# Half of a power table, a scan, a join and its entries move from VectorE to GpSimd in an eight-core encoder block

## The chip, the cores and the metric

The kernel runs on the 8 NeuronCores of one Trainium2 chip, each core on 64 of the 512 tokens. The metric is the device time in microseconds (us) of the slowest core. Cores 0 to 3 are one die, cores 4 to 7 the other. No core writes to another one; each reads all weights for itself.

The engines are named as in the profile: PE is TensorE, DVE is VectorE, ACT is ScalarE, POOL is GpSimd, and SP is the queue that issues nearly all DMAs.

## What is computed

```python
h = rms_norm(x, norm1_g); proj = h @ w_in          # -> u, q, k, v, two gates
# S5 mixer: a diagonal complex state space, 64 groups of 64 states, 16 channels each
x_re, x_im = bb_re . u, bb_im . u                  # inputs of the states
h_t = a * h_(t-1) + x_t                            # associative_scan over the sequence
y = c_re . h_re - c_im . h_im + d_skip * u
y_a = gelu(y) * sigmoid(gelu(y) @ w_glu + b_glu)
y_b = sink_window_attention(q, k, v, sinks)        # window of 128, chunks of 64
merged = gate_a * (y_a @ w_a) + gate_b * (y_b @ w_b)
x = x + merged @ w_o
x = x + (silu(h2 @ w_gate) * (h2 @ w_up)) @ w_down # h2 = rms_norm(x, norm2_g), width 5632
return rms_norm(x, normf_g)
```

All is float32. x has the shape (1, 512, 2048).

## The kernel before

**Weights.** Each core streams all weights through a ring of up to 19 places in SBUF, in units of 1 MB (128 partitions x 2048 floats). SP issues the units in one fixed order. `load(u)` first waits until PE has finished the unit that lay in the same place (`units_done`, line 364 ff.), then issues the DMA at L390. Since SP is one queue, a unit whose place is not free holds all later ones. From unit 54 on (`CLOSE`, the first of job `a0`), a unit also waits until the unit three before it has arrived (L388), so that at most three are under way.

**Jobs.** A dense product is cut into jobs of 512 output columns for two halves of the partitions: `q0`, `g0` to `g3` (the gates), `b0`, `b1`, `l0`, `a0`, `a1`, `o0`, `o1`, then the feed-forward jobs `F0` to `F10` and the last ones. `g1:2-3` is the third quarter of job g1: 16 matmuls of 128x512 (L1001) on two units. When it ends, its two places are free and two later units may start.

**Order.** The list `ORDER` is read by every engine: each does its own part of each step, in the order of the list, with semaphores between them. Between the quarters of the g and b jobs stand the small steps of the state space and of the attention:

- `power1` (DVE): the powers a^1 to a^128 of the second 16 group pairs, by seven doublings (`double`, L345 to L348) in the tile `power`. The first table is made earlier.
- `tab0` to `tab7` (PE L1131, ACT L577): transposes of four group pairs of `power` into `v_t`.
- `past0` to `past7` (PE L1145, DVE L771 to L776): the product of the past tokens with `v_t`, into PSUM bank `side3`. DVE reads it, multiplies by `bb` and sums into `past`. The next past step of PE waits for DVE's read (`past_seen`).
- `bu0` to `bu7` (POOL L458, PE L1120, ACT L563): the block-diagonal `u_bd`, its product with `b_t`, and the eviction into `own`.
- `spread1` (POOL L435, L438): copies of powers into `a_dup`.
- `scan0`, `scan1` (DVE, `complex_add`, L156 to L159): seven steps of the scan in each of 8 pieces of 8 tokens, for the first and second half of the groups.
- `join`, `entry` (DVE): the state on entry to the 64 tokens, then to each of the 8 pieces. `fix` adds the entries to `own`.
- `scores`, `exps`, `probs`, `values`: the attention. `y0`, `y1` (PE L1191): the output product of the two halves.

POOL makes `u_bd` for a bu step only when it comes to that step in its own queue. DVE does scan, join, entry and fix of both halves.

## Time and profile before

| | us |
|---|---|
| median of 3 runs (lowest, highest) | 724.04 (723.8, 724.71) |
| the profiled execution, its own time | 730.18 |
| its span on the slowest core (core 6) | 728.4 |
| spans of the eight cores | 720.7 to 728.4 |

Busy time on core 6: PE 602.2 us (83%), DVE 200.9 us (28%), ACT 107.5 us (15%), POOL 22.7 us (3%). The DMA engines moved 236.65 MB at a mean of 325 GB/s.

A busy share is the part of the span in which an engine had an instruction in work. The DMA share is the mean busy share of the core's 16 DMA engines. A latency is the time from a DMA's issue on SP to its landing: if several units are queued it contains the waiting behind them, so a long latency means a deep queue.

### The profile page before, as it was taken

To read this page: it belongs to the slowest core of one execution; us is meant where nothing else is said; L and a number is where in the kernel's file an instruction comes from. 1 tells how busy PE (TensorE), PEld (TensorE's weight loads), DVE (VectorE), ACT (ScalarE), POOL (GpSimd) and SP (SyncE) were. 2 spreads that over 40 slices of the span, in tenths; PEclk is the share of its full clock that TensorE was granted. 3 is DMA by queue.
4 is the path that set the end of the run, shared out by engine and by line. 5 is a ranking of instruction groups with operands and counts; after the bars stand their busy time and mean duration, and the time that the engine had idled before them with its cause. 6 is when DMAs were issued, how large, how long until landed. Compare 5 with 4: busy or idle time off the path is not lost.

```text
span 728.4 us, 7766 instructions; the slowest of 8 cores (720.7 to 728.4 us)
## 1 busy us (share of the span) xinstructions
PE 602.2 (83%) x3173; PEld 281.9 (39%) x3173; DVE 200.9 (28%) x421; ACT 107.5 (15%) x196; POOL 22.7 (3%) x35
## 2 busy tenths in 40 slices
PE   9999999999979288998987787777787777878664
PEld 7888847534434123332242222222222222224332
DVE  4987411599999711000000000000000000000001
ACT  5544441242121000011010000000000000001000
POOL 0000003032010000000000000000000000000000
PEclk9999999999989789887787778979777888788999
DMA  8999999999997999999999999999999999999995
GB/s 226 283 262 338 342 345 319 337 338 343 341 328 260 321 315 322 339 343 338 345 338 337 339 343 342 338 340 338 343 344 328 336 344 340 348 341 327 338 336 170
DMA packets 44754, 236.65 MB, mean 325 GB/s; under 512 B 6416, under 2 KB 15760, under 8 KB 17840
## 3 DMA queue, kind: packets, MB, share of 16 engines
q1 hardware_dynamic: 43648, 233.85, 96.1%
q10 hardware_dynamic: 864, 1.72, 0.7%
q0 software_dynamic: 208, 0.59, 0.4%
q8 instruction: 25, 0.41, 0.2%
q14 instruction: 9, 0.07, 0.0%
HBM read 235.56 MB, written 0.52 MB: 324 GB/s over the span
## 4 chain that ended last, share of the span: by engine, by line
DMA 54%; PE 30%; DVE 13%; issue 1%; ACT 1%; SPq 0%; DVEq 0%
DMA ring<-w_d 19%; DMA ring<-w_U 17%; DMA ring<-w_G 17%; PE acc L1001 14%; PE side L979 6%; DVE tmp L156 3%; PE turn L979 3%; PE acc L979 3%; DVE own L157 2%; DVE own L159 2%; PE side L1145 1%; DVE power L345 1%; DVE b_tmp L346 1%; DMA w_raw<-w_u 1%; PE side L1131 1%
## 5 line engine op out<-in xcount | busy, mean ns | idle before, releaser
L1001 PE MATMUL acc<-ring,xg 128*64 128x512 f32 x1024 | 272.7, 683 | 53.5 <-DMA ring<-w_U 52.2
L1001 PEld LDWEIGHTS acc<-ring,xg 128*64 128x64 f32 x1024 | 84.9, 153 | 219.8 <-issue 218.6
L944 DVE SCALAR_TENSOR_TENSOR s_c<-s_b,turn 128x256 f32<-128x256 f32 x11 | 4.6, 421 | 237.8 <-ACT s_b L637 237.8
L1001 PE MATMUL acc<-ring,m_t 128*64 128x512 f32 x176 | 49.8, 720 | 15.4 <-DMA ring<-w_d 13.9
L1005 PE MATMUL acc<-ring,m_t 128*64 128x256 f32 x352 | 44.5, 399 | 20.0 <-DMA ring<-w_d 19.8
L1005 PEld LDWEIGHTS acc<-ring,m_t 128*64 128x64 f32 x352 | 25.1, 141 | 38.7 <-DMA ring<-w_d 26.3
L1001 PEld LDWEIGHTS acc<-ring,m_t 128*64 128x64 f32 x176 | 15.5, 159 | 48.9 <-issue 47.2
L1001 PE MATMUL acc<-ring,mrg 128*64 128x512 f32 x128 | 33.0, 681 | 1.5 <-DVE mrg L934 1.5
L906 DVE SCALAR_TENSOR_TENSOR g_sb<-acc,resid 128x256 f32<-128x256 f32 (+1 forms) x3 | 1.5, 514 | 116.8 <-PE acc L1001 63.9
L546 ACT ACTIVATE g_sb<-acc,col 128x512 f32<-128x512 f32 x11 | 7.6, 686 | 159.8 <-PE acc L1001 158.1
L696 DVE TENSOR_TENSOR w_low<-w_raw,wk_hi 128x1024 fp32r<-128x1024 f32 x16 | 19.6, 1225 | 17.9 <-ACT wk_hi L496 15.7
L1225 PEld LDWEIGHTS turn<-ident,g_sb 128*128 128x128 f32 x100 | 11.1, 146 | 25.6 <-issue 17.9
L1225 PE MATMUL turn<-ident,g_sb 128*128 128x128 f32 x100 | 17.7, 302 | 3.4 <-ACT g_sb L546 2.9
L979 PE MATMUL side<-w_low,xk_hi 128*128 128x512 f32 x64 | 20.2, 391 | 0.1
L979 PE MATMUL side<-wk_hi,xk_hi 128*128 128x512 f32 x64 | 20.1, 391 | 0.0
L979 PE MATMUL side<-wk_hi,x_low 128*128 128x512 f32 x64 | 20.0, 389 | 0.0
L1001 PEld LDWEIGHTS acc<-ring,mrg 128*64 128x64 f32 x128 | 10.1, 153 | 22.7 <-issue 21.0
L1001 PE MATMUL acc<-ring,ya 128*64 128x512 f32 x64 | 15.9, 654 | 2.2 <-DVE ya L926 2.2
L496 ACT ACTIVATE wk_hi<-w_raw 128x1024 fp32r<-128x1024 f32 x15 | 15.7, 1049 | 5.8 <-DMA w_raw<-w_u 5.8
L488 ACT ACTIVATE xk_hi<-x_raw,vecs 128x512 fp32r<-128x512 f32 x16 | 11.6, 722 | 33.1 <-PE side L979 33.0
L1001 PE MATMUL acc<-ring,yb 128*64 128x512 f32 x64 | 14.4, 597 | 0.7 <-ACT yb L600 0.7
L156 DVE TENSOR_TENSOR tmp<-tmp,a_dup 128x512 f32<-128x512 f32 (+1 forms) x30 | 14.2, 473 | 0.9
(224 smaller groups left out, 545.8 us busy)
## 6 DMA issues: line engine op xcount, KB each, us to landing
ring<-w_G SPq DMA_DIRECT2D x44, 1024.0 KB, 9.2
ring<-w_U SPq DMA_DIRECT2D x44, 1024.0 KB, 9.1
ring<-w_d SPq DMA_DIRECT2D x43, 1024.0 KB, 9.2
ring<-w_g SPq DMA_DIRECT2D x32, 1024.0 KB, 18.8
ring<-w_o SPq DMA_DIRECT2D x16, 1024.0 KB, 9.6
ring<-w_q SPq DMA_DIRECT2D x8, 1024.0 KB, 20.2
ring<-w_b SPq DMA_DIRECT2D x8, 1024.0 KB, 23.4
ring<-w_a SPq DMA_DIRECT2D x8, 1024.0 KB, 9.3
```

The lines of the kernel that those rows point to most:

```text
L156: mine(v.tensor_tensor(t, prev.unsqueeze(2).to_broadcast(shape), a.unsqueeze(1).to_broadcast(shape), ALU.mult))
L157: mine(v.tensor_tensor(into, cur, t[:, :, 0], ALU.add))
L159: return v.tensor_tensor(by_part, by_part, t[:, :, 1].rearrange("p n (r g) -> p n r g", r=2)[:, :, ::-1, :], ALU.add)
L345: mine.count(v.tensor_tensor(power[:, gs, :, new], power[:, gs, :, old], a_re, ALU.mult))
L488: run(xk_hi[k % 2][:, :], x_of(x_raw, k), ACT.Copy, scale=vecs[:, k:k + 1]).then_inc(xhi_ready, 1)
L496: run(w_hi, w_of(w_raw, k), ACT.Copy).then_inc(whi_ready, 1)
L546: run(g_sb[nb % 2][:, :], acc[nb % 2][:, :], ACT.Copy, scale=scale).then_inc(g_ready, 1)
L696: v.tensor_tensor(w_of(w_low, k), w_of(w_raw, k), wk_hi[k % 2][:, :].bitcast(F32).rearrange("p (c n) -> p c n", n=P), ALU.subtract).then_i ...
L979: return mm(u_bank[i][:, :], x, w, start=start, stop=stop)
L1001: ins = mm(acc[nb % 2][rows, :], still[job[0]][:, k, :], k_tiles(ring[PLACE[us[e]]], NB)[:, j, :], **flags)
L1005: ins = mm(acc[nb % 2][rows, 0:NB // 2], still[job[0]][:, k, :], w, **flags)
L1225: ins = flip(turned_into[:, i], g_sb[nb % 2][:, P * i:P * i + P], ident[:, :])
```

## The change

`ORDER` is written anew between `power1` and `l0`; POOL takes over work of the second half. Lines of the program after the change have other numbers: L771 is L828 there, L1001 is L1041.

- Power table 1: POOL makes the group pairs 0 to 7 of the second table at the step `tab1` (44 doubling instructions), DVE the pairs 8 to 15 at `power1`. PE waits for POOL's half (`power_low`) before tab4 and tab5, for DVE's half before tab6 and tab7.
- The second half's scan (now 14 pieces of three instructions), join and entries run on POOL, with a scratch tile `p_pool` of its own. DVE's `fix1` waits for `entry1_ready`.
- `u_bd` for bu0 and bu1 is made on POOL at the step `kv`, ahead of the table.
- The sign change of `c_pad` moves from POOL to ACT.
- bu0 to bu7, tab4 to tab7 and past4 to past7 stand earlier, among g1 and g2. `scan1` stands ahead of g2.

```diff
-         "g0:3-4", "past3", "b_turn", "power1", "g1:0-1", "turn g0", "bu0", "bu1", "g1:1-2", "bu2", "bu3",
-         "g1:2-3", "bu4", "bu5", "scan0 1-4", "g1:3-4", "bu6", "bu7", "spread1", "scan0 4-8", "join0", "g2:0-1", "turn g1",
-         "tab4", "g2:1-2", "past4", "tab5", "entry0", "g2:2-3", "past5", "tab6", "fix0 0-2", "g2:3-4", "past6", "tab7", "bias",
...
+         "g0:3-4", "past3", "b_turn", "power1", "bu0", "bu1", "g1:0-1", "turn g0", "bu2", "bu3", "g1:1-2", "tab4", "scan0 1-4", "bu4", "bu5",
+         "g1:2-3", "past4", "tab5", "scan0 4-8", "bu6", "bu7", "spread1", "g1:3-4", "past5", "tab6", "join0", "entry0", "scan1", "g2:0-1",
+         "turn g1", "past6", "tab7", "bias", "g2:1-2", "past7", "join1", "entry1", "fix0 0-2", "g2:2-3", "scores", "exps", "fix0 2-4", "g2:3-4",
+         "g3:0-1", "turn g2", "fix0 4-8", "probs", "g3:1-2", "skip", "values", "yb", "g3:2-4", "y0", "fix1 0-4", "b0:0-1", "turn g3", "b0:1-2",
...
@@ gpsimd
+                elif step == "tab1":
+                    pool.wait_ge(tab_done, 4)
+                    pool.wait_ge(dup_ready, 8)
+                    m = HP // 2
+                    mine(v.tensor_copy(power[:, 0:m, :, POS - 2], lam[:, 8:10, HP:HP + m].rearrange("p r g -> p g r")))
+                    for n in (1, 2, 4, 8, 16, 32, 64):
+                        wide = min(m, P // n)
+                        for g0 in range(0, m, wide):
+                            double(v, mine, p_pool, n, g0, g0 + wide)
+                    v.memset(col[:, 2:3], 0.0).then_inc(power_low, 1)
...
+                elif step == "scan1":
+                    pool.wait_ge(own_in, 8)
+                    pool.wait_ge(dup_ready, 16)
...
+                    for s in range(1, L):
+                        for m in (0, MO // 2):
+                            ms = slice(m, m + MO // 2)
+                            mine(complex_add(v, mine, own[1][:, s, ms], own[1][:, s - 1, ms], a_dup[:, 1, 0], MO // 2, by_four))
+                elif step == "join1":
+                    pool.wait_ge(past_ready, 8)
+                    join(v, mine, 1, p_pool)
+                elif step == "entry1":
+                    enter(v, mine, 1, p_pool, entry1_ready)
@@ vector
-                    for n in (1, 2, 4, 8, 16, 32):
-                        double(v, mine, b_tmp, n, 0, HP)
-                    for g0 in (0, HP // 2):
-                        double(v, mine, b_tmp, 64, g0, g0 + HP // 2)
+                    for n in (1, 2, 4, 8, 16, 32):
+                        double(v, mine, tmp, n, HP // 2, HP)
+                    for g0 in (HP // 2, HP * 3 // 4):
+                        double(v, mine, tmp, 64, g0, g0 + HP // 4)
@@ tensor
-                    pe.wait_ge(power_ready, 1 + ct // 4)
+                    pe.wait_ge(*((power_ready, 1) if ct < 4 else (power_low, 1) if ct < 6 else (power_ready, 2)))
```

PE's queue, from the transposes of `bb` (L1107 before, L1147 after) on. The rows on `ring` are the stream of weights (eight rows for each quarter, two shown), those on `u_bd` the bu steps, those on `power` a tab step, those on `u_past` a past step. Before:

```order
L1107 MATMUL side<-ident,bb 64x64 x32
L1001 MATMUL acc<-ring_51,xg 64x512
...
L1225 MATMUL turn<-ident,g_sb_133 128x2x64 x4
L1120 MATMUL side<-u_bd_139,b_t 64x256 x4
L1120 MATMUL side<-u_bd_140,b_t 64x256 x4
L1001 MATMUL acc<-ring_53,xg 64x512
...
L1120 MATMUL side<-u_bd_139,b_t 64x256 x4
L1120 MATMUL side<-u_bd_140,b_t 64x256 x4
L1001 MATMUL acc<-ring_55,xg 64x512
```

After:

```order
L1147 MATMUL side<-ident,bb 64x64 x32
L1160 MATMUL side<-u_bd_139,b_t 64x256 x4
L1160 MATMUL side<-u_bd_140,b_t 64x256 x4
L1041 MATMUL acc<-ring_51,xg 64x512
...
L1041 MATMUL acc<-ring_53,xg 64x512
...
L1171 MATMUL side<-ident,power 128x128 x8
L1160 MATMUL side<-u_bd_139,b_t 64x256 x4
L1160 MATMUL side<-u_bd_140,b_t 64x256 x4
L1041 MATMUL acc<-ring_55,xg 64x512
...
L1185 MATMUL side<-u_past_125,v_t 64x64 x16
L1171 MATMUL side<-ident,power 128x128 x8
```

One pair of bu products now stands ahead of g1's first quarter, and tab4 ahead of its third; past4, tab5 and bu6, bu7 stand ahead of its fourth.

DVE's queue where PE waits for its reads of `side3`. `prods<-side` are the reads of a past step, the rows on `past` and `a_dup` are join0, those of 128x64 and 128x32 entry0. Before, where join0 ends, the read of past4 and then entry0 and the read of past5:

```order
L806 TENSOR_TENSOR tmp<-tmp 128x32
L771 TENSOR_TENSOR prods<-side,bb 128x32x16
...
L776 TENSOR_REDUCE past<-prods 128x32
L156 TENSOR_TENSOR tmp<-tmp,a_dup 128x64
...
L771 TENSOR_TENSOR prods<-side,bb 128x32x16
```

After, from the sum of past5 to the read of past6:

```order
L833 TENSOR_REDUCE past<-prods 128x32
L365 TENSOR_TENSOR tmp<-past,a_dup 128x64
...
L367 TENSOR_TENSOR tmp<-tmp 128x32
L155 TENSOR_TENSOR tmp<-tmp,a_dup 128x64
...
L828 TENSOR_TENSOR prods<-side,bb 128x32x16
```

join0 and entry0, 30 small instructions, now stand together between two past steps, while PE's past steps are further ahead in its own queue.

POOL's queue after the change, from the two early `u_bd` to the third one. It shows the table between them:

```order
L468 TENSOR_TENSOR u_bd_139<-u_turned,mask 128x256
L468 TENSOR_TENSOR u_bd_140<-u_turned,mask 128x256
L488 COPY power<-lam 128x16
...
L345 TENSOR_TENSOR power<-power 128x4x64
L346 TENSOR_TENSOR p_pool<-power 128x256
L347 TENSOR_TENSOR power<-power,p_pool 128x2x64
L348 TENSOR_TENSOR power<-power,p_pool 128x2x64
L493 MEMSET col 128x1
L468 TENSOR_TENSOR u_bd_139<-u_turned,mask 128x256
```

Before, the third `u_bd` followed the second directly; now 46 instructions stand between.

## Rows read from the trace of the kernel before

**Rows 1.** The page: busy tenths of the DMA engines in 40 slices of the span.
```profile
DMA  8999999999997999999999999999999999999995
```
**Rows 2.** The view of the cores: span, mean granted clock.
```profile
core 0: 726.5 us, clock 0.877
...
core 4: 720.7 us, clock 0.881
...
core 6: 728.4 us, clock 0.880
```
**Rows 3.** Stretches of cores 0, 4, 6: length, engines' busy time, clock, DMA share, GB/s.
```profile
160.00:180.00 20.00, 20.00 (x98) 7.75 (x96) 18.48 (x37) 6.36 (x12) 6.68 (x10) 0.81 0.90 295
...
160.00:180.00 20.00, 20.00 (x144) 9.27 (x144) 18.87 (x38) 7.10 (x14) 7.39 (x10) 1.00 0.99 338
...
220.00:240.00 20.00, 17.15 (x134) 7.18 (x128) 18.18 (x54) 1.21 (x2) 0.00 (x0) 1.00 0.80 269
```
**Rows 4.** Timeline of PE on core 4: start, length, line, tiles, count.
```profile
145.00 3.65 PE L1001 MATMUL acc<-ring,xg 128*64 128x512 f32 x16
...
156.51 3.65 PE L1001 MATMUL acc<-ring,xg 128*64 128x512 f32 x16
160.09 1.94 PE L1120 MATMUL side<-u_bd,b_t 64*64 64x256 f32 x16
...
175.95 1.10 PE L1145 MATMUL side<-u_past,v_t 128*64 128x64 f32 x32
176.98 1.09 PE L1131 MATMUL side<-ident,power 128*128 128x128 f32 x8
...
181.49 1.10 PE L1145 MATMUL side<-u_past,v_t 128*64 128x64 f32 x32
```
**Rows 5.** The same on core 0, whose granted clock is lower there.
```profile
162.75 2.33 PE L1120 MATMUL side<-u_bd,b_t 64*64 64x256 f32 x16
```
**Rows 6.** Latency: w_g issued 155-180 (cores 4, 0); w_b (cores 4, 0; core 4 182-184).
```profile
DMA to landing us min/median/max: 9.2/11.4/14.0
...
DMA to landing us min/median/max: 5.4/8.0/10.5
...
DMA to landing us min/median/max: 12.2/16.9/21.5
...
DMA to landing us min/median/max: 7.2/10.6/15.1
...
DMA to landing us min/median/max: 13.2/15.1/17.0
```
**Rows 7.** POOL: pairs of u_bd (core 6, core 4), and its group of spread instructions.
```profile
126.21 1.17 POOL L458 TENSOR_TENSOR u_bd<-u_turned,mask 128x256 f32<-128x256 f32 x2
...
155.81 2.27 POOL L458 TENSOR_TENSOR u_bd<-u_turned,mask 128x256 f32<-128x256 f32 x2 [3.76 <-PE side L1120]
...
L435 POOL TENSOR_SCALAR a_dup<-power 128x128 f32<-128x128 f32 x8 | 6.5, 811 | 1.5 <-DVE col L789 1.4
```
**Rows 8.** Timeline of DVE on core 6, from the end of past3 to past5.
```profile
144.50 1.22 DVE L776 TENSOR_REDUCE past<-prods 128x32 f32<-128x1024 f32 x1
...
153.50 1.22 DVE L346 TENSOR_TENSOR b_tmp<-power 128x1024 f32<-128x1024 f32 x1
...
157.52 1.63 DVE L346 TENSOR_TENSOR b_tmp<-power 128x1024 f32<-128x1024 f32 x1
...
164.95 0.15 DVE L789 COPY col<-vecs 128x1 f32<-128x1 f32 x1
...
176.94 0.27 DVE L804 TENSOR_TENSOR tmp<-past,a_dup 128x64 f32<-128x64 f32 x1
...
179.34 0.69 DVE L771 TENSOR_TENSOR prods<-side,bb 128x512 f32<-128x512 f32 x1
...
181.86 0.22 DVE L156 TENSOR_TENSOR tmp<-tmp,a_dup 128x64 f32<-128x64 f32 x1
...
186.84 0.69 DVE L771 TENSOR_TENSOR prods<-side,bb 128x512 f32<-128x512 f32 x1
```

More of the change, by code:

```diff
@@ L352, in scratch, with join, enter @@
             return (tmp if of is None else of)[:, 0:n * 4 * HP].rearrange("p (n q w) -> p n q w", q=2, w=2 * HP)
-        entry = tmp[:, 2 * TOK * MO - 2 * HP * MO:].rearrange("p (m w) -> p m w", w=2 * HP)
+        entry1 = at("entry1", [P, MO, 2 * HP], 172.5)
+        entry = (tmp[:, 2 * TOK * MO - 2 * HP * MO:].rearrange("p (m w) -> p m w", w=2 * HP), entry1)
+        def join(v, mine, h, scratch_):
+            tile = [past[:, HP * h:HP * h + HP, :, k].rearrange("p g r -> p r g") for k in range(QT)]
+            first = entry[h][:, 0, :].rearrange("p (r g) -> p r g", r=2)
+            t = scratch_[:, 0:4 * HP].rearrange("p (q r g) -> p q r g", q=2, r=2)
+            a = a_dup[:, h, 8].rearrange("p q (r g) -> p q r g", r=2)
+            for k in range(1, QT):
+                into = first if k == QT - 1 else tile[k]
+                mine(v.tensor_tensor(t, tile[k - 1].unsqueeze(1).to_broadcast([P, 2, 2, HP]), a, ALU.mult))
+                mine(v.tensor_tensor(into, tile[k], t[:, 0], ALU.add))
+                mine(v.tensor_tensor(into, into, t[:, 1, ::-1, :], ALU.add))
+        def enter(v, mine, h, scratch_, ready):
+            for m in range(MO - 1):
+                ins = complex_add(v, mine, own[h][:, L - 1, m:m + 1], entry[h][:, m:m + 1], a_dup[:, h, 7], 1,
+                                  scratch(1, scratch_), into=entry[h][:, m + 1:m + 2])
+                if m < MO - 2:
+                    mine(ins)
+            ins.then_inc(ready, 1)
         block = ctx.enter_context(nc.Block())
@@ L440, in spread, with own_rows @@
                                         sign, None, ALU.mult).then_inc(dup_ready, 1)
+            def own_rows(ct):
+                v.tensor_tensor(u_bd[ct % 2][:, :, :], u_turned[:, ct:ct + 1, :].to_broadcast([P, GT, TOK]),
+                                mask[:, :].unsqueeze(2).to_broadcast([P, GT, TOK]), ALU.mult).then_inc(bd_ready, 1)
             for step in ORDER:
@@ L449, in _ @@
                     spread(0)
+                    pool.wait_ge(ut_ready, 1)
+                    pool.wait_ge(mask_ready, 1)
+                    for ct in range(2):
+                        own_rows(ct)
+                elif step == "tab1":
[8 more added lines that the diff above has]
+                    v.memset(col[:, 2:3], 0.0).then_inc(power_low, 1)
@@ L450, in _ @@
                 elif step.startswith("bu"):
                     ct = int(step[-1])
-                    if ct == 0:
-                        pool.wait_ge(ut_ready, 1)
-                        pool.wait_ge(mask_ready, 1)
-                    elif ct >= 2:
+                    if ct >= 2:
                         pool.wait_ge(bu_done, ct - 1)
-                    v.tensor_tensor(u_bd[ct % 2][:, :, :], u_turned[:, ct:ct + 1, :].to_broadcast([P, GT, TOK]),
-                                    mask[:, :].unsqueeze(2).to_broadcast([P, GT, TOK]), ALU.mult).then_inc(bd_ready, 1)
+                        own_rows(ct)
@@ L597, in _ @@
                             ).then_inc(pt_ready, 1)
+                elif step == "skip":
+                    act.wait_ge(c_here, 16)
+                    run(c_pad[:, 1], c_pad[:, 1], ACT.Copy, scale=-1.0).then_inc(c_ready, 1)
                 elif step == "yb":
@@ new lines, in _ @@
+                elif step == "join0":
+                    dve.wait_ge(past_ready, 4)
+                    dve.wait_ge(dup_ready, 8)
+                    join(v, mine, 0, tmp)
+                elif kind == "scan0":
+                    dve.wait_ge(own_in, 4)
+                    dve.wait_ge(dup_ready, 8)
+                    for s in range(*map(int, rest.split("-"))):
+                        mine(complex_add(v, mine, own[0][:, s], own[0][:, s - 1], a_dup[:, 0, 0], MO, scratch(MO)))
+                elif step == "entry0":
+                    enter(v, mine, 0, tmp, entry_ready)
+                    dve.wait_ge(entry_ready, 1)
@@ L824, in _ @@
                 elif kind.startswith("fix"):
                     h = int(kind[-1])
+                    if h:
+                        dve.wait_ge(entry1_ready, 1)
                     for s in range(*map(int, rest.split("-"))):
-                        ins = complex_add(v, mine, own[h][:, s], entry, a_dup[:, h, s], MO, scratch(MO))
+                        ins = complex_add(v, mine, own[h][:, s], entry[h][:, :, :], a_dup[:, h, s], MO, scratch(MO))
                         if s < L - 1:
```

43 lines of the change are left out of this document (7 added, 36 removed), and 4 rows, old and new, of the table ORDER.

## The prediction, made before the changed kernel had run

> **What bounds the kernel now.** I read the page's DMA line first. The DMA engines are busy nine tenths or more in 37 of 40 slices [rows 1]; the exceptions are the start, the end and one slice near 220 us. So the kernel ends when 236.65 MB have passed, and an engine matters only where it keeps a weight unit from being issued. The chain of waits through DVE from 143 to 246 us looks like a bound, but while it ran the weights kept streaming: what DVE saves there does not shorten the stream.
>
> Second, I looked for DMA time that is lost, core by core [rows 2, 3]. In 160 to 180 us core 4 has a share of 0.99. Core 0 (core 1 is like it) has 0.90, so 2.0 us are lost; its clock is 0.81 there. Core 6 has 0.80 in 220 to 240, 4.0 us lost, a hole of that size that no other core shows. So the most a faster DVE can give back is 4 us on core 6, 2 us on core 0, and next to nothing on core 4.
>
> Third, the reverse: how much later may PE free a place before DMA runs dry? The latency tells it [rows 6]. On core 4 the units issued in 155 to 180 us land after 9.2 to 14.0 us, later ones (w_b) after 12.2 or more, so several are queued. On core 0 they land after 5.4 to 10.5 us, median 8.0, then 7.2 at least, with the engines already partly idle. I take 7.2 us as the floor: a unit issued with less queue ahead of it than that leaves the engines idle. Core 4's reserve is its latency less 7.2.
>
> **The change: PE's stream of weights.** All prices are for core 4 [rows 4]: a quarter 3.58 us (156.51 to 160.09), a pair of bu 1.9, a past step 1.03 (175.95 to 176.98), a tab step about the same. Nothing is added to PE; work is moved ahead of quarters. How much later each quarter ends is the work moved past it:
>
> - g1, first and second quarter: one bu pair, +1.9.
> - g1, third: bu pair and tab4, +2.9 (ends at 163.0 rather than 160.1).
> - g1, fourth: bu pair, tab4, past4, tab5, +5.0.
> - g2, first: tab4 to tab6, past4, past5, +5.1.
> - g2, second: tab4 to tab7 and past4 to past6 less the tab4 that stood there, +6.2.
> - g2, third: past7 and tab7, past5, past6, tab6 are new ahead of it, +5.1, if PE doesn't wait.
>
> Each end frees two places. Before, the pairs issued after these ends had latencies of 9.2 (third quarter of g1) rising to 12.2 (second of g2) and 13.2 (third of g2) [rows 6]. Less the shift this leaves 9.2 - 2.9 = 6.3, 12.2 - 6.2 = 6.0 and 13.2 - 5.1 = 8.1. The first two are under the floor, by up to 1.2 us. So core 4 loses about 1.2 us of DMA time by PE's new order alone, and nothing later gives it back: it is a stream without gaps.
>
> On core 0 the products take 2.33 rather than 1.94 us [rows 4, 5], 1.2 times as long, and its latencies stand at the floor. The largest shift, 6.2 x 1.2 = 7.4 us, is then lost nearly whole: 6.8 us.
>
> **POOL's half table.** It starts behind POOL's two u_bd, at 127.4 (126.21 + 1.17) [rows 7], when tab1 is about done too. It has 44 instructions and 6,096 elements per partition (48 n for the doubling of width n, and the widths 1 to 64 sum to 127). A 256-element product takes 0.58 us there [rows 7], 2.3 ns per element if nothing is fixed: 14 us is the lower bound. The spread instructions take 811 ns for 128 elements, 6.3 ns per element, but these have other strides: 38 us is the upper bound. I take 22 us, nearest to the product row as the same operation, with some 0.2 us of fixed cost and waiting for each of 44: the end is at 149.5. PE comes to bu2 at 145.0 + 1.9 + 3.6 + 0.6 = 151.1 [rows 4], and the third u_bd needs 0.6 to 1.2 us more. So I put the wait at 0 to 1, taken as 1 us on the fast cores. bu2 now stands behind the table in POOL's queue, and behind bu2 on PE stand all quarters: what the table is late, every core loses.
>
> **DVE.** Its table is 19.2 us now (144.50 + 1.22 = 145.7 to 164.95) [rows 8] and has half the elements after: half would be 9.6, and with its fixed part I take 11, to 156.7. Three scan steps of 1.65 (seven took from 165.0 to 176.94, some of them slowed) end at 161.6. DVE then waits for PE's past4, done at 164.0 on the fast cores. From there: past4 2.5 (179.34 to 181.86) to 166.6; four scan steps to 173.2; past5 to 175.7; join0 2.4 to 178.1; entry0 5.0 to 183.1; the read of past6, 1.4, to 184.5 [rows 8]. PE comes to past7 at 182.3 and must wait for that read, 2.2 us. So g2's third quarter ends 5.1 + 2.2 = 7.3 us later, and 13.2 - 7.3 = 5.9, or 1.3 us under the floor: no more than already lost, if DVE keeps its pace.
>
> **It won't keep it.** POOL and DVE slow each other: the same 1024-element product of DVE took 1.22 us alone and 1.63 beside an u_bd, and two u_bd took 2.27 us beside the table, 1.17 otherwise [rows 7, 8]. So one 256-element product of POOL costs DVE about 0.4 us. POOL's scan1 has 14 rounds of one such product and two of half size, so up to 0.8 us per round. It starts near 168.5, after bu7 and spread1. Until DVE reads past6, DVE has about 12 us of work with both inputs in SBUF (three scan steps, join0, entry0). A round takes POOL 1.5 us alone and perhaps 2.5 in contention. That is 5 to 7 rounds, 4 us; the bounds are 0 (a gap falls between them) and 7. I take 4. Then PE waits 6 us for past7, and the fast cores lose 1.3 + 4 + 1 = 6.3 us in all.
>
> Later, DVE comes to probs at 184.5 + 1.1 + 2.5 + 3.3 + 3.0 + 9.9 + 1.6 = 206 to 213 us, and PE, at 197.6 there, waits for it. Before it waited there too. The places of g3 come free some 10 to 14 us later, but their units had 16.9 us of latency at the median [rows 6], and the stream is itself 6 us late by then. This costs nothing more unless contention goes past 9 us. POOL's scan1, join1 and entries end at 200 to 215; fix1's last part waits for PE's turn b0 at about 238, so they are hidden.
>
> **The sum.** Core 0: 6.8, plus 1 for DVE and POOL, 726.5 + 7.8 = 734.3. A core at full clock whose span is near core 0's: +6.3, so 732 to 733. Core 6 has more queue, and loses little: 730. The slowest goes from 728.4 to 734.3, +5.9, and the profiled execution from 730.18 to 736. That execution was 6.1 us over the median of the runs; on the median I put the same difference: 724.0 + 5.9 = 730.
>
> **The rivals.**
>
> *POOL's table is late.* At 5 ns per element, between the two rows, it takes 30 us, ends at 158 and holds bu2 for 7 us. It decides from about 151 us on, microsecond for microsecond: 724 + 5.9 + 6 = 736. For it: the strides of `power`, and contention with DVE's own table from 145.6 on. Against: the product row. Chance 0.13.
>
> *The queue hides it.* If the floor is nearer 5.4 us, the least latency that core 0 shows, and contention is small, core 4 loses nothing. Core 0's largest shift then costs 5 us against the slowest core's 728.4, or less if its clock doesn't fall. The time is 724 to 727. Chance 0.20, of it 0.13 for a time within 0.2%.
>
> *Faster.* The hole of 4 us on core 6 closes, because places come free later and fewer units are queued at once, and with the clock up on cores 0 and 1 their 2 us come back too: DVE's chain up to y1 shortens and PE's wait for it with it. Price: -4 us, 720. It decides if the slowest core in the timed runs is one with such a hole and no core loses more than 2 us at g1 and g2. Against: the shifts above are arithmetic on instructions that are surely moved. Chance 0.09.
>
> *Full exclusion.* Each DVE operation waits out a whole POOL operation. In 12 us of work DVE has some 39 instructions, by 0.3 us each for POOL's, 12 us rather than 4: 724 + 5.9 + 7 = 737. The slowed rows speak for two thirds of that per operation (0.4 of 0.6 us), so it isn't far. Chance 0.06.
>
> The Trainium skill (SBUF — State Buffer, Who interferes with whom) says that a DVE instruction with two SBUF inputs contends with a GpSimd instruction that reads SBUF, and that whoever comes first keeps the shared port for its whole instruction. That is the last rival's rule. The rows agree that there is a cost, and show less than a whole instruction.
>
> **How the numbers follow.** The forecast has 0.52, the others 0.13, 0.20, 0.09 and 0.06. Below 722.6 lies 0.09, within 0.2% of 724.04 (722.6 to 725.5; about what a measurement of this kernel tells from none) 0.13, above it 0.78. The forecast's own range is 727 to 734. The range for 8 in 10 leaves out most of the faster rival and the far end of the slow ones: 723 to 737.
>
> **What would show it.** PE on core 4: g1's third quarter ends near 163 and g2's second near 182; a wait of PE at bu2 of 0 to 1 us, of about 6 us at past7 for DVE's read, and of 9 to 15 us at probs. The DMA share in 160 to 200 us falls to about 0.85 on all cores, and to 0.8 or less on cores with a clock of 0.81. POOL's table lasts 22 us, DVE's power table 11 to 13. I am wrong if the DMA share stays at 0.99 through 160 to 200 (then the queue was deeper than the latency suggests), or if PE stands at bu2 for several microseconds.

## The result, and the profile after

The first four executions of the changed kernel took 737.79, 747.38, 763.43 and 763.74 us (median 755.4), against 724.0 before: a ratio of 1.0255, interval 1.0142 to 1.0368. In three of them a pair of cores ran at a lower clock than the rest and was 12 to 30 us longer, as it also is in nine of 72 later executions of the kernel before (749 to 757 us), so this part is not put down to the change. A second measurement gave 740.08 against 726.23: **ratio 1.019, interval 1.0174 to 1.0207, or 13.8 us slower**. The forecast was 730, 5.9 us slower, with 727 to 734 as its own range and 723 to 737 as the wider one. The sign was right. The size was less than half of what was measured, and the time is outside both ranges.

The profiled execution took 737.79 us. Its page and two of its cores, against [rows 1, 2]:

```profile
DMA  8999979999789999999999999999999999999995
```
```profile
core 0: 735.2 us, clock 0.859
...
core 4: 736.0 us, clock 0.906
```

Slices 11 and 12, near 184 to 221 us, are at 7 and 8 now; they were at 9. Slice 6, near 92 to 110 us, is at 7 as well: in 80 to 120 us 2.0 us of transfer time are lost in the mean of the cores, 1.2 before. The run e4 below loses as much there (2.1 us) and is no slower than the kernel before, so the cost is looked for behind it. Core 4 is 15.3 us longer than in [rows 2]. Where the stream is lost shows in the stretches of core 4 (length, busy time of PE, PEld, DVE, ACT, POOL, granted clock, DMA share, GB/s), against [rows 3]:

```profile
160.00:180.00 20.00, 18.38 (x160) 9.11 (x156) 19.14 (x33) 7.44 (x15) 15.57 (x24) 1.00 0.93 290
180.00:200.00 20.00, 8.99 (x92) 5.26 (x94) 18.03 (x38) 1.09 (x2) 15.76 (x29) 0.71 0.78 260
200.00:220.00 20.00, 13.46 (x82) 5.44 (x78) 17.65 (x35) 4.46 (x19) 11.86 (x30) 0.84 0.89 267
220.00:240.00 20.00, 19.41 (x134) 8.83 (x136) 7.30 (x14) 3.44 (x5) 0.00 (x0) 0.85 0.98 306
```

The share was 0.99 in the first stretch before. Twenty times one less the share, summed, is 8.4 us of transfer time lost. All eight cores show it in the same places.

PE on core 4 (start, length, line, tiles, count, idle time before and what ended it), which answers to [rows 4]:

```profile
152.83 1.95 PE L1160 MATMUL side<-u_bd,b_t 64*64 64x256 f32 x16
...
161.19 3.65 PE L1041 MATMUL acc<-ring,xg 128*64 128x512 f32 x16
...
182.16 3.65 PE L1041 MATMUL acc<-ring,xg 128*64 128x512 f32 x16
196.77 1.98 PE L1185 MATMUL side<-u_past,v_t 128*64 128x64 f32 x32 [10.96 <-DVE prods L831]
198.50 5.39 PE L1041 MATMUL acc<-ring,xg 128*64 128x512 f32 x16
...
205.72 7.09 PE L1041 MATMUL acc<-ring,xg 128*64 128x512 f32 x32
213.05 0.66 PE L1265 MATMUL turn<-ident,g_sb 128*128 128x128 f32 x4 [0.25 <-ACT g_sb L600]
220.59 1.97 PE L1204 MATMUL side<-ident,prob 128*128 128x128 f32 x8 [6.88 <-DVE prob L891]
222.49 5.36 PE L1041 MATMUL acc<-ring,xg 128*64 128x512 f32 x16
```

bu2 starts without a wait (first row), so POOL's table is in time. PE waits 10.96 us at past7 for DVE's read of past6, then 6.88 at probs. After each wait the next quarter takes 5.4 us, not 3.65, and past7 itself 1.98, not 1.10: the granted clock of 180 to 200 us is 0.71. The three last quarters of g3 stand behind probs, where before they stood ahead of it.

DVE on core 4, against [rows 8]: the end of its table, past5, join0, two instructions of entry0, and the read of past6:

```profile
160.91 0.15 DVE L845 COPY col<-vecs 128x1 f32<-128x1 f32 x1
...
178.55 0.69 DVE L828 TENSOR_TENSOR prods<-side,bb 128x512 f32<-128x512 f32 x1
...
181.07 0.51 DVE L365 TENSOR_TENSOR tmp<-past,a_dup 128x64 f32<-128x64 f32 x1
...
186.09 0.36 DVE L155 TENSOR_TENSOR tmp<-tmp,a_dup 128x64 f32<-128x64 f32 x1
186.48 0.73 DVE L156 TENSOR_TENSOR tmp<-own,tmp 128x32 f32<-128x32 f32 x1
...
195.27 0.69 DVE L828 TENSOR_TENSOR prods<-side,bb 128x512 f32<-128x512 f32 x1
```

join0 takes 5.0 us (181.07 to 186.09) instead of 2.4, entry0 9.2 instead of 5.0. POOL on core 4: the start and the end of its half table, and the first, third and thirteenth of scan1's 14 rounds:

```profile
129.47 0.21 POOL L488 COPY power<-lam 128x16 f32<-128x16 f32 x1 [0.16 <-PE side L1171]
...
149.76 0.10 POOL L493 MEMSET col<- 128x1 f32 x1
...
169.92 0.73 POOL L155 TENSOR_TENSOR p_pool<-own,a_dup 128x256 f32<-128x256 f32 x1 [2.92 <-ACT own L617]
...
174.25 1.06 POOL L155 TENSOR_TENSOR p_pool<-own,a_dup 128x256 f32<-128x256 f32 x1
...
194.24 0.72 POOL L155 TENSOR_TENSOR p_pool<-own,a_dup 128x256 f32<-128x256 f32 x1
```

### The profile page after: what moved, and what is told of

It is laid out like the page before. It is cut to its first block, busy times and chain, and to the rows that moved or that the text cites. A ratio compares the mean times of both kernels' runs of the same rounds, so it can differ in the third digit from the quotient of the medians.

```text
span 736.0 us, 7833 instructions; the slowest of 8 cores (731.1 to 736.0 us)
## 1 busy us (share of the span) xinstructions
PE 590.4 (80%) x3173; PEld 279.3 (38%) x3173; DVE 187.0 (25%) x370; ACT 108.6 (15%) x197; POOL 73.4 (10%) x152
## 4 chain that ended last, share of the span: by engine, by line
DMA 68%; PE 21%; DVE 9%; issue 1%; SPq 0%; ACT 0%; DVEq 0%
DMA ring<-w_U 19%; DMA ring<-w_d 19%; DMA ring<-w_G 17%; DMA ring<-w_o 7%; PE side L1019 6%; PE acc L1041 5%; DMA ring<-w_a 4%; PE turn L1019 3%; PE acc L1019 3%; DVE tmp L155 2%; DMA ring<-w_l 1%; DVE own L156 1%; DVE own L158 1%; PE side L1185 1%; DMA w_raw<-w_u 1%
## 5 line engine op out<-in xcount | busy, mean ns | idle before, releaser
L1041 PE MATMUL acc<-ring,xg 128*64 128x512 f32 x1024 | 267.6, 672 | 56.6 <-DMA ring<-w_U 55.3
L1041 PEld LDWEIGHTS acc<-ring,xg 128*64 128x64 f32 x1024 | 84.1, 151 | 220.3 <-issue 219.1
L1041 PE MATMUL acc<-ring,m_t 128*64 128x512 f32 x176 | 45.2, 659 | 22.8 <-DMA ring<-w_d 21.4
L1045 PE MATMUL acc<-ring,m_t 128*64 128x256 f32 x352 | 42.6, 385 | 20.7 <-DMA ring<-w_d 20.7
L1045 PEld LDWEIGHTS acc<-ring,m_t 128*64 128x64 f32 x352 | 23.9, 136 | 38.5 <-DMA ring<-w_d 27.0
L1041 PEld LDWEIGHTS acc<-ring,m_t 128*64 128x64 f32 x176 | 14.9, 150 | 52.5 <-issue 50.7
L1041 PE MATMUL acc<-ring,mrg 128*64 128x512 f32 x128 | 33.1, 683 | 1.5 <-DVE mrg L974 1.5
L753 DVE TENSOR_TENSOR w_low<-w_raw,wk_hi 128x1024 fp32r<-128x1024 f32 x16 | 19.6, 1225 | 18.5 <-ACT wk_hi L550 15.8
L1185 PE MATMUL side<-u_past,v_t 128*64 128x64 f32 x256 | 9.8, 234 | 12.6 <-DVE prods L831 12.6
L1041 PEld LDWEIGHTS acc<-ring,mrg 128*64 128x64 f32 x128 | 10.0, 153 | 22.8 <-issue 21.1
L1041 PE MATMUL acc<-ring,ya 128*64 128x512 f32 x64 | 15.9, 654 | 2.2 <-DVE ya L966 2.2
L1185 PEld LDWEIGHTS side<-u_past,v_t 128*64 128x64 f32 x256 | 9.4, 149 | 16.7 <-issue 16.7
```

The source lines that it names most:

```text
L753: v.tensor_tensor(w_of(w_low, k), w_of(w_raw, k), wk_hi[k % 2][:, :].bitcast(F32).rearrange("p (c n) -> p c n", n=P), ALU.subtract).then_i ...
L1041: ins = mm(acc[nb % 2][rows, :], still[job[0]][:, k, :], k_tiles(ring[PLACE[us[e]]], NB)[:, j, :], **flags)
L1045: ins = mm(acc[nb % 2][rows, 0:NB // 2], still[job[0]][:, k, :], w, **flags)
L1185: ins = mm(out_[64 * h:64 * h + 64, n0:n0 + QT * GC], v_t[:, g, r, 64 * h:64 * h + 64], u_past[ct // 4][:, :, c0:c0 + GC], start=True, sto ...
```

## The experiments

All are edits of the changed kernel, but for e7, which is one of the kernel before. Each number is the ratio to the kernel before on the same chip. "Lost" is 20 us times one less the DMA share, as a mean of all eight cores in the profiled execution, in three stretches. The waits are PE's on core 4, at past7, at turn g2 and at probs. Besides, e7 waits 8.0 at tab4, and PE waits at past6 1.2 us before, 1.7 in e1, e3, e5, e10 and e11, and 3.9 in e4. The row of the kernel before is of the traced execution of 730.18 us, which is 4 to 6 us above its medians. e2 and e8 leave out arithmetic of the second half, so their output is not the reference's.

| run | waits, us | lost 160-180 | 180-200 | 200-240 | ratio (interval) |
|---|---|---|---|---|---|
| before | 0, 0, 5.3 | 0.5 | 0.1 | 0.7 | 1 |
| e1 the changed kernel | 11.0, 0.2, 7.0 | 2.4 | 4.7 | 4.2 | 1.019 (1.0174-1.0207) |
| e2 no scan, join, entries on POOL | 3.3, 0.2, 6.9 | 2.5 | 0 | 0 | 1.0032 (1.0018-1.0045) |
| e3 reads first | 0, 12.5, 6.5 | 2.6 | 0 | 8.6 | 1.0175 (1.0159-1.0192) |
| e4 old order, new split | 0, 0, 4.6 | 0.3 | 0 | 0.1 | 1.0014 (0.9999-1.0028) |
| e5 reads and probs first | 0, 0.6, 0.8 | 3.0 | 0 | 0 | 1.0019 (0.9976-1.0061) |
| e6 = e4 with reads first | 0, 0, 3.5 | 0.2 | 0 | 0 | 0.9976 (0.993-1.0022) |
| e7 new order, no split | 2.3, 0.2, 7.6 | 11.0 | 2.9 | 0.1 | 1.0181 (1.0103-1.026) |
| e8 POOL's scan only copies | 5.2, 0.2, 7.1 | 3.4 | 0.2 | 1.4 | 1.0103 (1.0014-1.0192) |
| e9 = e5, tab and past later | 0, 5.0, 0 | 1.2 | 0.4 | 0.2 | 1.0021 (1.0007-1.0034) |
| e10 = e1, a step moved to no effect | 11.0, 0.4, 7.0 | 2.2 | 4.7 | 4.2 | 1.0203 (1.0177-1.0229) |
| e11 g3 ahead of probs | 11.0, 0.3, 0 | 1.7 | 4.8 | 2.2 | 1.0145 (1.0124-1.0166) |
| e12 scan1 held back | 3.3, 0.6, 11.0 | 2.9 | 0 | 4.5 | 1.0108 (1.0091-1.0125) |

### e1: the changed kernel again

> The changed kernel itself, once more. In its first four runs six of the eight cores had spans of 729 to 737 us, and in three runs a pair of cores (0 and 1, or 6 and 7) stood at 745 to 762 at a lower clock. If the pair is brought about by the change (PE waits 11 us at past7, then runs at half clock), at least half of the executions here have it again and the kernel before has none: median above 745. If it comes by chance to any kernel, it appears in at most one of these executions or in those of the kernel before too, and the median is 735 to 738.

The second of the two, but for the size: four executions of 737.93 to 740.25, whose median is 2 us above its range, while the kernel before is at 750 to 753 us in three of 21. The table and what follows go by the ratio of 1.019.

### e2: scan, join and entries left off POOL

```diff
-                            mine(complex_add(v, mine, own[1][:, s, ms], own[1][:, s - 1, ms], ...))
-                    join(v, mine, 1, p_pool)
-                    enter(v, mine, 1, p_pool, entry1_ready)
+                    v.memset(entry1[:, :, :], 0.0).then_inc(entry1_ready, 1)
```

> The changed kernel with the arithmetic of POOL's scan, join and entries of the second half left out (only its waits and the signal to DVE stay, so the second half's output is not the reference's). Theory, contention: DVE's scan0, join0 and entry0 fall back to 6.6, 2.4 and 5.0 us, DVE reads past6 at 186 to 187 rather than 195.3, PE waits 2 to 3 us at past7 rather than 11, the 13 us gap between two landings near 205 us shrinks to 5 or 6, and the slowest core of an undisturbed run is at 728 to 730. Rival, the order alone: the past steps stand ahead of the quarters whatever POOL does, the places come free late all the same, and the time stays at 734 or more though PE waits less. Rival, POOL's half table and u_bd are the costly part: PE's wait at past7 stays over 6 us.

As the first expectation has it. The ratio falls from 1.019 to 1.0032: **11.5 of the 13.8 us go with POOL's scan, join and entries**. PE on core 4, and DVE's read of past6:

```profile
185.59 1.98 PE L1179 MATMUL side<-u_past,v_t 128*64 128x64 f32 x32 [3.26 <-DVE prods L825]
187.32 4.37 PE L1035 MATMUL acc<-ring,xg 128*64 128x512 f32 x16
```
```profile
184.09 0.69 DVE L822 TENSOR_TENSOR prods<-side,bb 128x512 f32<-128x512 f32 x1
```

and its stretches:

```profile
160.00:180.00 20.00, 20.00 (x194) 10.63 (x192) 18.80 (x42) 7.12 (x14) 5.26 (x9) 1.00 0.87 291
180.00:200.00 20.00, 16.74 (x122) 7.57 (x120) 17.57 (x44) 3.08 (x16) 0.31 (x1) 0.91 1.00 333
```

The wait at past7 is 3.3 us and the hole of 180 to 200 is gone. What is left, 2.3 us, is the new order's with the half table on POOL, and the transfer time of this run is lost in 160 to 180. DVE's groups by form in 160 to 200 us say how it was slowed (line, tiles, shapes, count, busy us, mean ns, idle). The changed kernel, beside POOL's scan:

```profile
L156 DVE TENSOR_TENSOR tmp<-own,tmp 128x32 f32<-128x32 f32 x7 | 4.0, 578 | 0.2
...
L155 DVE TENSOR_TENSOR tmp<-tmp,a_dup 128x64 f32<-128x64 f32 x7 | 3.1, 439 | 0.2
L828 DVE TENSOR_TENSOR prods<-side,bb 128x512 f32<-128x512 f32 x4 | 2.8, 691 | 1.0 <-PE side L1185 0.9
...
L365 DVE TENSOR_TENSOR tmp<-past,a_dup 128x64 f32<-128x64 f32 x3 | 2.1, 688 | 0.1
...
L158 DVE TENSOR_TENSOR tmp<-tmp 128x32 f32<-128x32 f32 x7 | 1.3, 192 | 0.2
```

The run without it:

```profile
L822 DVE TENSOR_TENSOR prods<-side,bb 128x512 f32<-128x512 f32 x4 | 2.8, 692 | 1.0 <-PE side L1179 0.9
...
L155 DVE TENSOR_TENSOR tmp<-tmp,a_dup 128x64 f32<-128x64 f32 x7 | 1.6, 225 | 0.2
L156 DVE TENSOR_TENSOR tmp<-own,tmp 128x32 f32<-128x32 f32 x7 | 1.3, 192 | 0.2
...
L365 DVE TENSOR_TENSOR tmp<-past,a_dup 128x64 f32<-128x64 f32 x3 | 0.8, 267 | 0.1
```

The addition of 32 elements at L156 goes from 192 to 578 ns, the products of 64 from 225 and 267 to 439 and 688. The other addition of 32 elements, at L158, the third of each round of entry0, keeps its 192. The product of 512 elements that reads PSUM (`side`) stays at 691.

### e3: DVE's reads first

```diff
-         ... "tab6", "join0", "entry0", "scan1", "g2:0-1",
+         ... "tab6", "scan1", "g2:0-1",
-         ... "past7", "join1", "entry1", "fix0 0-2", "g2:2-3", "scores", "exps", ...
+         ... "past7", "join0", "entry0", "join1", "entry1", "fix0 0-2", "g2:2-3", "scores", "exps", ...
```

> DVE's join0 and entry0 put behind its read of past7; POOL works as in the changed kernel. Theory, contention on the way to the read: with 14 us of slowed work taken out of DVE's queue ahead of past6, its read comes at about 182 to 183 and PE waits 0 to 2 us at past7; the units of the places freed then are issued 8 to 9 us sooner and the slowest core is at 727 to 730. join0, entry0 and fix0 move back and end near 218 as before, so PE's wait at probs is the same 7 us or 2 more. Rival, the order alone costs the time: 734 or more. Rival, the lost time only moves on to probs: the wait at past7 goes, that at probs grows by 9 and the time stays at 733 to 736.

The third expectation came true, at another place than named. PE on core 4:

```profile
185.76 1.10 PE L1185 MATMUL side<-u_past,v_t 128*64 128x64 f32 x32
...
211.75 1.11 PE L1265 MATMUL turn<-ident,g_sb 128*128 128x128 f32 x4 [12.54 <-ACT g_sb L600]
219.35 1.97 PE L1204 MATMUL side<-ident,prob 128*128 128x128 f32 x8 [6.49 <-DVE prob L891]
```

and two of its stretches:

```profile
180.00:200.00 20.00, 19.04 (x168) 8.96 (x168) 16.05 (x35) 1.09 (x2) 17.34 (x35) 1.00 1.00 322
...
220.00:240.00 20.00, 20.00 (x137) 8.65 (x137) 6.77 (x13) 3.44 (x5) 0.00 (x0) 0.87 0.60 195
```

No wait at past7, a full stream in 180 to 200, and 8 us lost in 220 to 240. In ACT's queue exps stands ahead of the eviction for turn g2, and exps waits for DVE's scores, which now stand behind join0, entry0 and the first part of fix0. The wait changed its place and its engine and cost about the same: 1.0175 against 1.019.

### e4: the old order with the new split

```diff
-         ... "bu0", "bu1", "g1:0-1", ..., "g1:1-2", "tab4", ..., "g1:2-3", "past4", "tab5", ..., "g1:3-4", "past5", "tab6", ...
+         ... "g1:0-1", "turn g0", "bu0", "bu1", "g1:1-2", ..., "g1:3-4", "bu6", "bu7", "spread1", "scan1", "scan0 4-8", "join0", "g2:0-1", ...
```

The rest of the list too is that of the kernel before, with join1 and entry1 behind past7.

> POOL keeps the half table, scan1, join1 and entries, but every engine goes through the steps in the order of the kernel before, scan1 behind spread1. Theory: the quarters of the weights end where they ended before, past steps stand behind them, so DVE's slowed work delays no place by more than 2 us and the time is 724 to 727, equal to before. Rival, contention costs wherever it falls: DVE's chain to probs is later by 5 us or more, PE's wait there grows and the time is 729 or more. Rival, faster: DVE is 8 us ahead through the half table and the time is 720 to 722.

1.0014: the same as before, with the same contention on DVE (entry0 takes 9.1 us there too). The places of the weights come free as before, and next to nothing is lost, though PE waits 3.9 us at past6. DVE's work, made less by the split, gains nothing either: PE's wait at y1 falls from 9.90 to 3.93 us, in a time when the stream is full anyway.

### e5: reads and probs ahead of join0's successors

```diff
-         "past7", "join1", "entry1", "fix0 0-2", "g2:2-3", "scores", "exps", "fix0 2-4", "g2:3-4",
-         "g3:0-1", "turn g2", "fix0 4-8", "probs", "g3:1-2", ..., "g3:2-4", "y0", "fix1 0-4", "b0:0-1", "turn g3",
+         "past7", "join1", "entry1", "g2:2-3", "scores", "exps", "join0", "g2:3-4",
+         "g3:0-1", "turn g2", "probs", "entry0", "fix0 0-2", "fix0 2-4", "fix0 4-8", "g3:1-2", ..., "g3:2-4", "b0:0-1", "turn g3", "y0", "fix1 0-4",
```

(join0 and entry0 also leave their place ahead of scan1, as in e3.)

> The changed kernel with DVE's queue turned round: it reads past6 and past7, then does the scores, join0, and the probs, and only after these entry0 and fix0; y0 stands behind the first quarter of b0. POOL works as in the changed kernel, so DVE's work is slowed as before. Theory: what costs the time is the sum of PE's waits at past7, turn g2 and probs (18 to 21 us in the changed kernel and in the run that only put the reads first), since three quarters of g3 stand behind probs; here that sum is 4 us or less, the DMA share of 180 to 240 us is 0.98 or more, and only the 2.4 to 3 us that are lost in 160 to 180 us stay: 1.003 to 1.005 times before, 728 to 730. Rival, the wait moves on to y0, which now needs entry0 and fix0 behind everything: PE waits over 6 us there and the time is 733 or more. Rival, the contention itself slows the transfers: the DMA share stays under 0.9 in 180 to 200 us though PE doesn't wait.

As the theory has it: waits of 0.6 and 0.8 us, 3.0 us lost in 160 to 180, none after. The ratio, 1.0019, has both 1 and the 1.003 to 1.005 of the theory in its interval. On core 4:

```profile
160.00:180.00 20.00, 19.24 (x167) 9.59 (x165) 19.18 (x31) 8.30 (x16) 14.81 (x23) 1.00 0.84 311
180.00:200.00 20.00, 19.04 (x168) 8.96 (x168) 13.70 (x26) 4.46 (x20) 17.41 (x34) 1.00 1.00 316
```

In 180 to 200 us POOL is busy for 17.4 us beside DVE's 13.7 (15.8 and 18.0 in the changed kernel), and the DMA share is 1.00. So contention itself slows no transfer here. It costs where PE waits for DVE's slowed work.

### e6: the old order, reads first

```diff
-         ... "past4", "tab5", "entry0", ..., "tab6", "fix0 0-2", ..., "bias", "fix0 2-4", ..., "exps", "fix0 4-8", "g3:2-4", "probs",
+         ... "past4", "tab5", ..., "tab6", ..., "bias", ..., "exps", "entry0", "g3:2-4", "probs", "fix0 0-2", "fix0 2-4", "fix0 4-8",
```

> The run with the order of before (half table and scan1 on POOL) with entry0 and fix0 put behind DVE's read of past7, entry0 behind the scores and fix0 behind probs. Theory, the stream of weights sets the end: PE's waits at past6 and probs (8.5 us together) shrink to 2 or 3 us, the DMA share has been 0.97 or more all along and the time does not change: 725 to 727. Rival, these waits still cost: 720 to 723. Rival, y0 becomes late and opens a hole behind it: 728 or more.

As the theory has it: PE waits 5 us less than in e4 (3.5 at probs, against 3.9 at past6 and 4.6 at probs), the stream was full already, and the ratio of 0.9976 has 1 in its interval. A version that beats the kernel before was not found.

### e7: the order alone

```diff
-         ... "g1:0-1", "turn g0", "bu0", "bu1", "g1:1-2", ... (the kernel before)
+         ... "bu0", "bu1", "g1:0-1", "turn g0", "bu2", "bu3", "g1:1-2", "tab4", ... "yb", "scan1 1-4", "g3:2-4", "scan1 4-8", "join1", "entry1", ...
```

This is the list `ORDER` of the changed kernel, with scan1, join1 and entry1 on DVE behind values.

> The other part of the change alone: the new order of the steps, all arithmetic on DVE as in the kernel before (POOL makes no table and no scan), scan1, join1 and entry1 behind values. Theory: the order needs POOL's half: DVE's whole table ends at 165 to 166, PE stands 6 to 7 us at tab4, which is ahead of three quarters of g1, and nothing gives that back; past6 is read at 190 to 192 and PE waits 6 to 8 us more at past7: 735 to 740. Rival, the queue of transfers hides the wait at tab4: 728 to 731, less than the changed kernel, and then contention is the whole cost of the change.

PE on core 4 stands 8 us at tab4, for the end of DVE's whole table:

```profile
154.50 2.31 PE L1000 MATMUL acc<-ring,xg 128*64 128x512 f32 x10
164.82 1.97 PE L1130 MATMUL side<-ident,power 128*128 128x128 f32 x8 [8.01 <-DVE col L788]
```

and the DMA share of that stretch is 0.49:

```profile
160.00:180.00 20.00, 15.18 (x112) 8.24 (x114) 15.75 (x27) 6.29 (x12) 4.82 (x10) 0.83 0.49 144
```

So the half table on POOL is what the new order needs, and without it the order loses 11 us there. The time is as the theory has it, the second wait is not: PE waits 2.3 us at past7, not 6 to 8 more than before. Of the table's 2.9 us in 180 to 200 most are lost on cores 6 and 7, whose share is 0.60 there; the other six have 0.90 or more. The two parts can't be priced alone and added: the table saves what the order would lose, and the scan then gives it away again.

### e8: copies in the place of POOL's scan

```diff
-                            mine(complex_add(v, mine, own[1][:, s, ms], own[1][:, s - 1, ms], ...))
+                            mine(v.tensor_scalar(by_four, old.unsqueeze(2).to_broadcast(...), 1.0, None, ALU.mult))
+                            mine(v.tensor_scalar(now, by_four[:, :, 0], 1.0, None, ALU.mult))
+                            mine(v.tensor_scalar(now, by_four[:, :, 1], 1.0, None, ALU.mult))
```

> The contention by itself: in the changed kernel the 42 instructions of POOL's scan1 (14 rounds of three) are replaced by instructions of one input with the same shapes and the same waits, which only copy (the scan of the second half is left out). Theory, any POOL instruction that reads SBUF holds DVE up: join0 still takes about 5 us and entry0 9 us rather than 2.4 and 5.0, PE's wait at past7 is 9 to 12 us and the time 735 or more. Rival, only two inputs on both sides collide: join0 and entry0 fall to 2.4 and 5.0 us, PE waits 2 to 3 us at past7 and the time is 728 to 730.

Between the two. DVE's work is nearer to the rival, the time is midway. DVE in 160 to 200 us:

```profile
L156 DVE TENSOR_TENSOR tmp<-own,tmp 128x32 f32<-128x32 f32 x7 | 2.0, 290 | 0.2
L155 DVE TENSOR_TENSOR tmp<-tmp,a_dup 128x64 f32<-128x64 f32 x7 | 1.9, 275 | 0.2
```

join0 takes 2.6 us and entry0 6.2, though POOL's copies are as long and as dense as its products were (889 ns for 256 elements, against 804). With the four scan steps DVE loses 1.9 us beside the copies and 9.4 beside the products, and PE's wait at past7 is 1.9 us longer than in e2. So two inputs on both engines are needed for the great part of DVE's loss. For the time it is not shown: this run's interval is wide, and its two fastest executions of 732.69 and 733.44 are some 7 us above the kernel before, more than the 3.7 us of lost transfer time that the profile has over before.

### e9: the steps one quarter later

```diff
-         "g1:1-2", "tab4", "scan0 1-4", "bu4", "bu5", "g1:2-3", "past4", "tab5", ..., "g1:3-4", "past5", "tab6", "scan1", "g2:0-1",
-         "turn g1", "past6", "tab7", "bias", "g2:1-2", "past7", "join1", "entry1", "g2:2-3", "scores",
+         "g1:1-2", "scan0 1-4", "bu4", "bu5", "g1:2-3", "tab4", ..., "g1:3-4", "past4", "tab5", "scan1", "g2:0-1",
+         "turn g1", "past5", "tab6", "g2:1-2", "past6", "tab7", "bias", "g2:2-3", "past7", "join1", "entry1", "scores",
```

> The run with probs ahead of join0's successors, in which PE hardly waits, with every tab and past step from tab4 on moved behind one more quarter of weights; the pairs of bu stay ahead. The third and fourth quarter of g1 then end 2.9 and 1 to 2 us sooner than in that run, and g2's first three by 2 us each. Theory: what was left of the loss there (a DMA share of 0.81 to 0.93 in 160 to 180 us, some 3 us) comes from the steps put ahead of the quarters; half of the shift leaves 0 to 1.5 us of it: share 0.93 or more, 726 to 728. Rival, the pairs of bu ahead of the quarters, or the slower POOL table, bring that loss: the share stays at 0.85 and the time at 729.

The loss in 160 to 180 falls from 3.0 to 1.2 us in the mean of the cores, on core 4 to a share of 0.98, as the theory has it; the pairs of bu are still ahead, and with them 1.2 us are lost against 0.5 before, so they cost little. The time, 1.0021, can't be told from e5's. A new wait of 5 us at turn g2 (DVE's scores waited 4.08 us for the load of `bias`) was harmless.

### e10: a step moved to no effect

```diff
-         ... "entry0", "scan1", "g2:0-1", ..., "past7", "join1",
+         ... "entry0", "g2:0-1", ..., "past7", "scan1", "join1",
```

> The changed kernel with POOL's scan1 held back behind past7, so that it runs beside fix0 and the probs rather than beside scan0, join0 and entry0. Theory, the waits only move: past7 waits 2 to 4 us rather than 11 and the DMA share of 180 to 200 us is 0.98 or more; DVE's fix0 is slowed by 4 to 6 us instead, PE waits 11 to 13 us at probs rather than 7, with three quarters of g3 behind it, and some 3 to 6 us are lost in 200 to 240 us: 730 to 734. Rival, contention costs only ahead of past7: 728 to 730, like the run without POOL's scan. Rival, nothing is gained: 736 or more.

The number is that of the last rival, nothing is gained, but none of the three was tested. POOL has no instruction in any of the steps between, so its own queue did not change: PE waits 11.04 us at past7 and 6.96 at probs. The run only repeats e1.

### e11: g3 ahead of probs

```diff
-         ... "fix0 4-8", "probs", "g3:1-2", "skip", "values", "yb", "g3:2-4", "y0",
+         ... "fix0 4-8", "g3:1-2", "g3:2-4", "probs", "skip", "values", "yb", "y0",
```

> The changed kernel with the last three quarters of g3 ahead of probs, as the kernel before has them; everything up to turn g2, with PE's wait of 11 us at past7, stays. Theory: the wait at probs costs through the quarters behind it: the DMA share stays at 0.75 to 0.8 in 180 to 200 us, is 0.93 or more in 200 to 240 us, and the time falls by the 2.5 us that were lost there, to 733 to 736. Rival, my prediction's step, the wait at probs costs nothing because the stream is late already: 737 to 740, as the changed kernel. Rival, the wait at past7 is harmless too once places come free evenly: 730 or less.

The time falls as the theory has it, a little less far than its 736: 736.58 us against 726.78. The ratio is 0.0045 lower than e1's, 3.3 us, and 0.0058 lower than that of e10 on the same chip, 4.2 us. The share of 220 to 240 us on core 4 is 0.99 again, 180 to 200 stays as bad:

```profile
180.00:200.00 20.00, 9.03 (x65) 4.52 (x66) 18.00 (x38) 1.09 (x2) 14.76 (x27) 0.69 0.72 241
200.00:220.00 20.00, 19.74 (x116) 7.64 (x114) 17.21 (x34) 4.46 (x19) 11.65 (x30) 0.97 0.86 272
220.00:240.00 20.00, 20.00 (x151) 8.70 (x148) 6.77 (x13) 4.43 (x7) 0.00 (x0) 1.00 0.99 342
```

### e12: scan1 held back by a wait

```diff
                     pool.wait_ge(dup_ready, 16)
+                    pool.wait_ge(past_seen, 7)
```

> What the run before was meant to be: moving scan1 behind past7 changed nothing in POOL's own queue, where nothing stands between, so POOL began it as early as ever and that run only repeats the changed kernel. Here POOL waits until DVE has read past6 before it starts scan1. Theory, the waits move: DVE reads past6 at 185 to 187 us, PE waits 2 to 4 us at past7 rather than 11, the DMA share of 180 to 200 us is 0.98 or more; scan1 runs from 187 to 215 beside fix0 and the probs, PE waits 9 to 13 us at probs with three quarters of g3 behind it, and 2 to 6 us are lost in 200 to 240 us: 730 to 734. Rival, contention costs only ahead of past7: 728 to 730, like the run without POOL's scan. Rival, the same sum of waits whatever is done: 737 or more.

As the theory has it. PE on core 4:

```profile
186.99 1.15 PE L1186 MATMUL side<-u_past,v_t 128*64 128x64 f32 x32 [3.26 <-DVE prods L832]
...
214.40 1.97 PE L1205 MATMUL side<-ident,prob 128*128 128x128 f32 x8 [11.01 <-DVE prob L892]
```

POOL's scan is the same work, only later. Ahead of past7 it cost 11.5 us over e2, here 5.5 (1.0108 against 1.0032): the wait at past7 is as in e2, that at probs 4 us longer.

## Why the prediction was off, step by step

**The bound.** Right. The kernel is held by the stream of weights, and an engine matters only through the places it frees. e4, e5, e6 and e9 have less or other work on DVE, more or fewer waits of PE, and all lie within 0.25% of before, since the stream stays nearly full. The others are slower in the order in which they lose transfer time: over before, e2, e8, e12, e11 and e1 lose 1.2, 3.7, 6.1, 7.4 and 10.0 us in the three stretches and are 2.3, 7.5, 7.8, 10.5 and 13.8 us slower. The lost time is thus half to four fifths of the cost. Part of the rest comes from the row of before, whose traced execution was itself longer than the median; how much of it is not shown.

**The order alone, 1.2 us on the fast cores and 6.8 on core 0.** The first half had the place right and the size at half: 2.4 to 3.0 us are lost in 160 to 180 in e1, e2 and e5 (0.5 before), at the place that was named (on core 4 of the changed kernel g1's third quarter ended at 164.8 rather than 163, g2's second at 185.8 rather than 182; 1.9 us of that were there before bu0 began, 1.7 are a wait at past6). e9 shows that it is mostly the tab and past steps. The second half did not happen. Core 0's clock of 0.81 was one execution's; after the change it was 1.00 on all cores until 180 us. The forecast of 730 was made from core 0's sum, in which DVE and POOL had 1 us, where that of the fast cores gave them 5. The term that made the forecast was thus not the one that acted. The floor of 7.2 us was too high as well: in e6 a unit landed 6.4 us after its issue on core 4, and 3.0 us after the unit before it, the usual distance.

**POOL's half table, 22 us.** Right: 20.3 us (129.47 to 149.76), and no wait at bu2.

**DVE's read of past6, done at 184.5 uncontended, wait 2.2.** Nearly: in e2 it starts at 184.1, is done at 185.4, and the wait is 3.3. DVE's half table ended at 159.2 there, not 156.7; most of that was spare time ahead of past4.

**Contention, "I take 4", bounds 0 and 7.** This step failed. DVE lost 2.6 us in scan0's last four steps, 2.6 in join0 and 4.2 in entry0 (e1's kernel against e2), 9.4 in all, and PE waited 11 us at past7 rather than 6. The price of a round held: up to 0.8 us were charged, some 0.75 were paid (9.4 us over twelve and a half rounds). The number of rounds was wrong: 5 to 7 were charged, and POOL was in its thirteenth when DVE read past6. I had divided 12 us of DVE's work by 2.5 us a round. The work was 13.9 us (four scan steps, not three), past5's read of 2.5 us lies among it and lets POOL run on, the 9.4 us of slowing count as well, and POOL's rounds behind 178.9 took 1.9 us. From DVE's side: its 42 instructions there lost on average 0.2 us each in scan0 and entry0 and 0.3 in join0, whether they take 0.2 or 0.7 us alone. So the cost goes by their number, not by their time; in entry0 two of three waited beside POOL instructions of 0.45 to 0.78 us and the third did not. My rival of full exclusion, 12 us at a chance of 0.06, was the nearer one (its own terms give 8 us over the forecast and so 738, not 737).

The Trainium skill (SBUF — State Buffer, Who interferes with whom) has the engine that comes first keep the shared port for its whole instruction, for two SBUF inputs on DVE against any GpSimd instruction that reads SBUF. The trace of the changed kernel fits the first half: the two-input additions of L156 tripled, while DVE's products with PSUM and its reductions (1.22 us) did not change. e8's copies on POOL read SBUF as well and slowed the same DVE instructions by a fifth to a half, not threefold; there the measurement decides against the rule's whole instruction.

**The wait at probs, "costs nothing more unless contention goes past 9 us".** This failed too. The contention did pass 9, and the new order has three quarters of g3 behind probs. e11, in which they stand ahead of it, is 3.3 to 4.2 us faster, and e3 moves the loss behind past7 to waits at turn g2 and probs. I had compared the lateness of the places with the old queue of 16.9 us, but that queue was gone by then: on core 4 the first two units issued after past7 landed after 5.7 and 9.7 us, the first after probs after 8.0.

**The clock behind a wait.** Not in the forecast, which had only core 0's lower clock. After the wait of 11 us PE runs past7 in 1.98 rather than 1.10 us and a quarter in 5.39 rather than 3.65, 2.6 us more before the next places are free, and again 1.7 at probs. Even a wait of 3.3 us is followed by a quarter of 4.37 (e2); behind the wait of 1.7 us at past6 the quarter keeps its 3.65.

**The sum.** The 13.8 us are 2.3 for the order with the half table (e2) and 11.5 for POOL's scan, join and entries beside DVE. Of the whole, 3.3 to 4.2 hang on the place of probs (e11). How much is the wait at past7 itself, and how much the lower clock behind it, no run tells apart.
